# First weighted rows between two query steps, bank clearing moved, and three dots ahead of a norm, in a two-block transformer kernel

**Trace summary.** The page is one execution under the profiler, slowest core; times in us unless marked ns, Lnnn a source line. Parts: engine busy times, 40 slices in busy tenths (PEclk is TensorE's granted clock), DMA queues, the critical chain, the costliest instruction groups (busy, mean ns, idle before and its releaser), DMA issues.

```text
span 1404.4 us, 16168 instructions
## 1 busy us (share of the span) xinstructions
PE 1176.0 (84%) x5988; PEld 725.1 (52%) x5988; DVE 706.5 (50%) x1837; ACT 389.2 (28%) x1084; POOL 289.6 (21%) x275
## 2 busy tenths in 40 slices
PE   5999999878999987778777778778999997767876
PEld 3887877764555532223322223227888874323332
DVE  2365522486676777767767776544631514111112
ACT  2113532222332333333323334222521512000002
POOL 0000000014434444444444444420030000000000
PEclk9999998999999999999999999999999998988999
DMA  8721236389999999999999999998320574999996
GB/s 350 307 79 60 91 136 284 136 344 376 421 421 421 420 422 420 422 420 409 421 419 415 415 418 399 421 383 332 121 91 31 192 317 194 425 423 424 427 424 272
DMA packets 60137, 453.06 MB, mean 323 GB/s; under 512 B 6688, under 2 KB 6944, under 8 KB 10016
## 3 DMA queue, kind: packets, MB, share of 16 engines
q0 software_dynamic: 36864, 268.45, 46.3%
q1 hardware_dynamic: 22768, 182.26, 32.0%
q10 hardware_dynamic: 432, 1.40, 0.2%
HBM read 451.03 MB, written 1.05 MB: 322 GB/s over the span
## 4 chain that ended last, share of the span: by engine, by line
PE 52%; DMA 35%; DVE 7%; ACT 4%; issue 2%; SPq 0%; DVEq 0%; ACTq 0%
DMA arena<-uv_in,arena 27%; PE bank L2346 12%; PE bank L2214 9%; DMA wring<-moe_in 5%; PE bank L2435 4%; PE bank L2309 3%; PE bank L2687 3%; PE bank L2701 3%; DVE arena L1716 2%; PE bank L2649 2%; DMA arena<-moe_in 2%; DMA wring<-stream_in 2%; PE bank L2676 2%; PE bank L2432 2%; PE bank L590 1%
## 5 line engine op out<-in xcount | busy, mean ns | idle before, releaser
L2346 PE MATMUL bank<-arena 128*128 128x512 f32 x1024 | 477.4, 609 | 118.4 <-ACT arena L1006 118.2
L1716 DVE CUSTOM_DVE_ANT_0 arena<-arena 128x1024 f32<-128x1024 f32 x256 | 313.9, 1226 | 199.1 <-DMA arena<-uv_in,arena 198.8
L732 POOL DMA_INDIRECT arena<-uv_in,arena x256 | 274.9, 1074 | 662.9 <-PE bank L2346 372.3
L2346 PEld LDWEIGHTS bank<-arena 128*128 128x128 f32 x1024 | 187.6, 192 | 379.7 <-ACT arena L1006 195.0
L998 ACT ACTIVATE arena<-arena 128x2 f32<-128x2 f32 x128 | 26.2, 205 | 419.6 <-DVE arena L1716 419.4
L2214 PE MATMUL bank<-wring,arena 128*128 128x256 f32 x608 | 134.5, 382 | 1.3 <-DVE arena L1314 1.3
L2214 PEld LDWEIGHTS bank<-wring,arena 128*128 128x128 f32 x608 | 115.8, 192 | 17.6 <-DMA wring<-stream_in 1.3
L1006 ACT ACTIVATE arena<-const,arena 128x128 f32<-128x128 f32 x256 | 86.7, 385 | 0.0
L2687 PE MATMUL bank<-arena 128*32 128x512 f32 x288 | 66.4, 615 | 11.3 <-DMA wring<-moe_in 7.9
L2309 PEld LDWEIGHTS bank<-arena,wring 128*128 128x128 f32 x384 | 57.8, 199 | 22.1 <-issue 19.6
L2309 PE MATMUL bank<-arena,wring 128*128 128x128 f32 (+1 forms) x384 | 64.1, 317 | 4.2 <-DVE arena L1544 4.2
(11 more groups left out here) (451 smaller groups left out, 1327.8 us busy)
## 6 DMA issues: line engine op xcount, KB each, us to landing
wring<-stream_in SPq DMA_DIRECT2D x67, 1024.0 KB, 8.9
arena<-moe_in SPq DMA_DIRECT2D x16, 2048.0 KB, 18.0
wring<-moe_in SPq DMA_DIRECT2D x16, 2048.0 KB, 19.3
arena<-moe_in SPq DMA_DIRECT2D x24, 1024.0 KB, 21.4
wring<-moe_in SPq DMA_DIRECT2D x10, 1024.0 KB, 24.5
arena<-uv_in,arena POOLq DMA_INDIRECT x256, 12.8
arena<-moe_in SPq DMA_DIRECT2D x6, 512.0 KB, 11.4
xT<-xT_in SPq DMA_DIRECT2D x1, 1024.0 KB, 5.2
```

Of the source, the lines that this page charges most:

```text
L732: pool.indirect_dma_start(G[:, j, :], None, uv_d, src).then_inc(gathered[j], 16)
L1716: v.tensor_tensor_reduce(out=junk, in0=G[:, j, 0:D], in1=h2[:, t, :], scale=1.0, scalar=0.0, op0=ALU.mult, op1=ALU.add, accum_out=dots[:, ...
L2346: ins = mm(bank[1 + 2 * tile + c][:, :], diag[:, j, :], G[:, j, D + c * 512:D + (c + 1) * 512], start=False, stop=False, skip_group_check= ...
```

**Old kernel.**

| what | value |
|---|---|
| median of 3 runs | 1407.31 us (1407.3 to 1409.14) |
| profiled execution | 1406.19 us, span 1404.4 us |
| TensorE busy | 1176.0 us (84%) |
| VectorE busy | 706.5 us (50%) |
| ScalarE busy | 389.2 us (28%) |
| gathers on GpSimd's queue | 268.45 MB, 46.3% of the DMA engines' span |
| all DMA | 453.06 MB, mean 323 GB/s |

**Reference program.**

```python
def peer_ffn(h, w_query, sub_keys, expert_u, expert_v):
    def block_fn(hb):                      # 128 tokens
        q = (hb @ w_query).reshape(t, PEER_HEADS, 2, PEER_HALF)
        s = jnp.einsum('thpc,hpnc->thpn', q, sub_keys)
        v1, i1 = lax.top_k(s[:, :, 0], PEER_TOPK)
        v2, i2 = lax.top_k(s[:, :, 1], PEER_TOPK)
        cand = (v1[..., :, None] + v2[..., None, :]).reshape(...)
        cand_idx = (i1[..., :, None] * PEER_NKEYS + i2[..., None, :]).reshape(...)
        best, pos = lax.top_k(cand, PEER_TOPK)
        experts = jnp.take_along_axis(cand_idx, pos, axis=-1)
        gate = jax.nn.softmax(best, axis=-1)
        u = expert_u[experts]
        vsel = expert_v[experts]
        act = jax.nn.gelu(jnp.einsum('thkd,td->thk', u, hb), approximate=False)
        return jnp.einsum('thk,thkd->td', gate * act, vsel)
```

**Change tried.** Weights and rows of slots 0 to 3 of the first unit are taken out of the loop over the units: ScalarE makes the weights of slots 0 and 1 ahead of the copies of step 2, those of slots 2 and 3 ahead of the copies of step 3; TensorE does two rows between the query and the key scores of each of these steps. Banks 1 and 2 are cleared ahead of the sums for tile 1's norm, banks 3 and 4 after the tenth half unit. VectorE takes dots 0 to 2 with no piece of other work behind dots 0 and 1, and 4, 4, 4, 3, 3, 3, 3 pieces behind dots 2 to 8 (3 behind each of dots 0 to 8 before).

```diff
+AHEAD = 2
@@ ScalarE
             tile_root(1)
-            queries_out(2)
-            scores_out(2)
-            queries_out(3)
-            scores_out(3)
@@
+            for i in range(AHEAD):
+                weights(0, 0, i)
+                queries_out(2 + i)
+                scores_out(2 + i)
+
@@
                     for g in range(GS // PAIR):
-                        weights(unit, half, g)
+                        if n_half > 0 or g >= AHEAD:
+                            weights(unit, half, g)
@@ VectorE
-                            advance(early, 3 if unit == 0 else 2 if i < 4 else 1)
+                            advance(early, (0, 0, 4, 4, 4, 3, 3, 3, 3)[i] if unit == 0 else 2 if i < 4 else 1)
@@ TensorE
             project_out(1)
+            pe.wait_ge(mod_out, 12)
+
+            def clear(b):
+
+                mm(bank[b][:, :], zero, const[:, 0:512], start=True, stop=False, skip_group_check=True)
+
+            clear(1)
+            clear(2)
             pe.wait_ge(tokens_out, 2)
             sums_over_features(pe, sq2[1], 2)
-            for s in (2, 3):
-                query(s)
-                key_scores(s)
-            pe.wait_ge(mod_out, 12)
-            for b in range(1, 5):
-                mm(bank[b][:, :], zero, const[:, 0:512], start=True, stop=False, skip_group_check=True)
+            for i in range(AHEAD):
+                query(2 + i)
+                weighted_rows(0, range(PAIR * i, PAIR * i + PAIR))
+                key_scores(2 + i)
@@
-                    weighted_rows(first, range(4))
+                    weighted_rows(first, range(PAIR * AHEAD if n_half == 0 else 0, 4))
@@
                     if n_half == 9:
                         turn_tokens(1)
+                        clear(3)
+                        clear(4)
```

**Predicted.** The DMA was taken to bound the gather stage; early gathers fill about 5 and 2 us of its 9.2 us hole, and about 6.5 us reach the end: 1407.3 - 6.5 = 1400.8 us, range 1398.6 to 1404.2.

**Outcome.** The edit hardly moved the run time (-0.46%).

The new kernel took 1401.21 us (median of 6 runs, 1396.82 to 1403.6) against 1407.3 us before (6 runs, 1405.56 to 1409.14): ratio 0.9954, 95% interval 0.994 to 0.9969, so 4.4 to 8.4 us less. The forecast was 1400.8 us.

A forecast was written before the change was run, and what follows sets the result against it.

The forecast's parts named there:

- The main cause: Start of the gather stage: a 9.2 us DMA hole at 11 GB/s, since the ninth gather waits for the first weighted row.
- The limit: Gather stage from 318.5 to 955 us: DMA full at 412 GB/s, so about 6.5 us should reach the end.
- The path to the first row: TensorE's query step 2 ends at 303.9 us, ScalarE's weights at about 303; slots 0 and 1 free some 9 us earlier.
- two gathers 5 us, the others 2, and 2 us empty: DMA hole: gathers into slots 0 and 1 fill about 5 us, slots 2 and 3 about 2, some 2 us stay empty.
- The eleventh gather was to come 4 to 5 us sooner: Slots 2 and 3, behind key scores and another query step, free near 313.6 us, 4 to 5 us earlier.
- The other side: First units: interleaved query steps, later keys and late clearing make TensorE the limit, about 1408.5 us; chance of slower 0.03.
- Late clearing of banks 3 and 4: Moved to where the DMA sets the pace; its 1.7 us were named among what could make TensorE the limit.

**Why the prediction was right, and which of its terms was off.**

**The main cause.** The kernel became faster because weighted rows now run between two query steps and free their slots earlier, so that gathers fill a hole in the DMA. Just after the first eight gathers the DMA engines moved 11 GB/s for 9.2 us before the change and 356 GB/s in the same stretch after it; the 3.2 MB more are 7.7 us at the later rate, out of 8.6 us by which the stretch from first to last dot became shorter (655.59 to 646.95 us; a second trace of the kernel before, with 654.41 us, makes it 7.5 us). With the rows alone put back behind the query steps, the kernel took 1406.68 us against 1407.46 us before, a ratio of 0.9992 with an interval (0.9975 to 1.0009) that holds 1, although 2.0 to 3.2 us of the stretch stayed won in its one trace. With the early rows as the only change it took 1402.12 us against 1406.47 us, a ratio of 0.9978 (0.9965 to 0.9991).

**The limit.** The forecast said that the DMA, full at 412 GB/s after the hole, carries whatever is won there to the end. It did: the lead was 7.9 us at dot 18 (counted from 0) and 8.64 us at the last of 256, and the DMA was full at 413 GB/s in between.

**The path to the first row.** It was put at 8.65 us behind the first dot, right at the end of a query step, with ScalarE's weights ready about 1 us sooner. It began 8.26 us behind it, with no wait. The 0.4 us between the two are not won by the change: in the second trace of the kernel before, too, that query step ended 8.26 us behind the first dot. The other two parts of the change are what made this possible: with the clearing put back in front of the first row the stretch grew by 3.9 us (1404.19 us timed), and with the dots put back behind the norm by 1.7 us, 0.74 of which is TensorE's wait for the weights, while another 0.74 may be a first refill that was longer in issuing (1399.92 us timed, which does not show it).

**The term that was off: two gathers 5 us, the others 2, and 2 us empty.** The forecast split the hole by how much DMA time each pair of early gathers fills. The first part held. With only the first pair of rows early, the DMA moved 373 GB/s for the first 5.58 us of the old hole, which is about 5 us at 412 GB/s. The others were put too low. With both pairs 7.7 us of the hole were filled, which leaves about 2.7 us for the second pair. In the stretch the run with one early pair seems to say more: 651.96 us, against 646.95 us with both pairs and 652.41 us with no early row, so 5.0 us for the second pair and 0.45 us for the first. But in that single trace TensorE's clock was granted at 0.50, its lower level, while the rows of slots 2 and 3 ran, and sixteen products took 8.85 us in place of 6.9 us. Without these 2.0 us the second pair would be worth about 3 us and the first about 2.4 us. This is an estimate that takes the 2.0 us to have reached the last dot, and no run confirms it. What that run does show is that early refills alone are not enough: behind the two of them the DMA moved 14 GB/s for 4 us, since the eleventh gather was issued 22.58 us behind the first dot, against 17.71 us with both pairs and 22.78 us with none.

**Two sizes.** About 2 us of the hole were to stay empty; by the DMA share of 0.92 over 9.2 us it was 0.7 us, and 1.3 us by the bytes moved (356 of 413 GB/s). The eleventh gather was to come 4 to 5 us sooner; it came 6.4 us sooner (17.71 against 24.07 us behind the first dot). Both lie on the same side, and the trace's 7.5 to 8.6 us are a little over the 6.5 us of the forecast, while the timed 6.1 us are a little under it. That the timed median came within 0.4 us of the forecast is partly luck, as its interval reaches from 4.4 to 8.4 us.

**The other side.** The forecast named TensorE as a possible limit in the first units, with the lead given back. There is no sign of it: the lead never fell below 7.8 us from dot 18 on. Late clearing of banks 3 and 4 cost nothing either: the lead was 8.47 us at dot 72 and 8.42 us at dot 80, on either side of it.

**What to carry to other kernels.**

Where a ring of buffers feeds a stage that the DMA limits, look for the place where the ring has been filled once and waits for its first release. Here what the idle DMA lost there was lost for good, and what was won there lasted to the last dot. Work in front of the first release can cost its own length, as 3.4 us of clearing cost 3.9 us here, but only if nothing else holds the release back: with the clearing and the dots moved and the rows left late, the first row came only 0.84 us sooner, as it then waited for ScalarE. Take the consumer's first steps ahead of unrelated work, and take enough of them that the refills go on without a break: with one early pair the DMA stood nearly empty for 4 us behind the two refills.

**What the runs showed of the hardware that was not expected.**

The DMA engines can look nearly full and move less. In the new kernel, just after the refills had begun to come one by one, they had a share of 0.98 at 332 GB/s; later in the stage, with the ring in full flow, the rate was 421 GB/s. Windows of the new kernel:

```profile
324.00:326.00 2.00, 2.00 (x6) 0.90 (x5) 1.51 (x5) 1.27 (x5) 0.94 (x1) 1.00 0.98 332
```

```profile
504.30:604.30 100.00, 76.72 (x171) 30.51 (x169) 72.17 (x192) 31.65 (x108) 42.81 (x40) 0.98 1.01 421
```

The Trainium skill, "DMA: Bandwidth & Descriptors", section "Bandwidth", has 341 GB/s for a transfer of 1 MB issued from GpSimd and 425 GB/s for one of 16 MB; the two rates of the trace, 332 and 421 GB/s, lie near these. That the cause is how many gathers of 1.05 MB wait in the queue is our reading; no run here varied that number alone.

The first refill after GpSimd's long wait took 0.93 to 1.98 us to issue in the eight traces (1.94 before, 1.24 in the new kernel, 0.94 with the rows put back), and the one right behind it 0.93 or 0.94 us in all eight. The median of all 256 is 0.94 us in each trace, but issues of up to 1.98 us occur later too. No run here tells what makes the difference.

TensorE's clock fell to its lower level, 1.2 GHz, although the clearing now fills a part of its idle time: granted 0.50 in the new kernel, after gaps in the output projection and 2.14 us of idleness ahead of the sums. Query step 2 took 4.33 us there, and 3.90 us in the first trace of before, where the clock was at 0.50 already during the sums ahead of it: they took 3.75 us, against 2.89 us in the new kernel. Both together took 7.22 us in the new kernel, and 7.65 and 7.22 us in the two traces of before, so these traces show no gain of clock from the clearing.

```profile
302.00:304.00 2.00, 2.00 (x12) 2.00 (x11) 1.43 (x4) 0.44 (x2) 0.00 (x0) 0.50 0.98 410
```
